# Summing the squares of eight tiles on GpSimd before TensorE's ones-product, in five norm openings of a two-layer decoder trunk

## The diff under test

In the openings of phases 1 to 5 GpSimd adds the eight tiles of squares down to three, in place in `f`: 0+1 and 2+3, then their sum, then 4+5 and 6+7. TensorE multiplies three tiles with ones where it multiplied eight, and waits for each of the three (`sq_sum`). Each addition on GpSimd waits for its square and for a count of `h_ready` (4 for the first, 6 for the second, 8 for the three last). On VectorE six of the eight `low_x` stand ahead of the reciprocal, and two behind it (and behind the four small products, in a mixer phase). Phase 0 stays as it is.

```diff
@@ VectorE, new_h
-                for kk in range(KT):
+                for kk in range(6):
                     low_x(kk)
                 invert(pre_root, bnd + 1, pre_inv, phases[bnd]["t_in"])
...
                     last.then_inc(glow_out, 1)
+                for kk in range(6, KT):
+                    low_x(kk)
@@ GpSimd
+            def add_h_squares(bnd, t0):
+                def add(dst, src, of_h):
+                    pool.wait_ge(sq_ready, 8 * bnd + src + 1)
+                    pool.wait_ge(h_ready, 8 * bnd + of_h)
+                    return pool.tensor_tensor(f[:, dst, t0:T], f[:, dst, t0:T], f[:, src, t0:T], ALU.add)
+                add(0, 1, 4).then_inc(sq_half, 1)
+                add(2, 3, 6).then_inc(sq_half, 1)
+                pool.wait_ge(sq_half, 2 * bnd)
+                add(0, 2, 8).then_inc(sq_sum, 1)
+                add(4, 5, 8).then_inc(sq_sum, 1)
+                add(6, 7, 8).then_inc(sq_sum, 1)
             for ph in phases:
                 bnd, t0 = ph["b"], ph["t_in"]
+                if bnd:
+                    add_h_squares(bnd, t0)
@@ TensorE, opening
-                pe.wait_ge(sq_ready, 8 * bnd + 8)
-                for kk in range(KT):
-                    last = add_tile(4, f[:, kk], t0, kk == 0, kk == KT - 1)
+                if bnd:
+                    for n in range(3):
+                        pe.wait_ge(sq_sum, 3 * (bnd - 1) + n + 1)
+                        last = add_tile(4, f[:, (0, 4, 6)[n]], t0, n == 0, n == 2)
+                else:
+                    pe.wait_ge(sq_ready, KT)
+                    for kk in range(KT):
+                        last = add_tile(4, f[:, kk], t0, kk == 0, kk == KT - 1)
                 last.then_inc(ss_pre, 1)
```

More of the change, by code:

```diff
@@ L266, in trunk @@
         sq_step = sem("sq_step")
+        sq_half = sem("sq_half")
+        sq_sum = sem("sq_sum")
         ss_post = sem("ss_post")
```

## What the kernel has to compute

```python
def rms_norm(x, g):
    xf = x.astype(jnp.float32)
    y = xf * lax.rsqrt(jnp.mean(xf * xf, axis=-1, keepdims=True) + EPS)
    return (y * g.astype(jnp.float32)).astype(x.dtype)
...
for l in range(DEPTH):
    f = swiglu(rms_norm(h, ffn1_pre[l]), ffn1_wg[l], ffn1_wu[l], ffn1_wd[l])
    h = h + FFN_RESID * rms_norm(f, ffn1_post[l])
    a = rms_norm(h, mix_pre[l])
    proj = a @ w_in[l]
    ...
    h = h + rms_norm(mix, mix_post[l])
    f = swiglu(rms_norm(h, ffn2_pre[l]), ffn2_wg[l], ffn2_wu[l], ffn2_wd[l])
    h = h + FFN_RESID * rms_norm(f, ffn2_post[l])
```

## The kernel as it stood

| what | value |
|---|---|
| median of 3 runs | 1043.32 us |
| profiled execution, its own time | 1044.4 us |
| its span | 1042.4 us |
| TensorE clock granted over the span | 0.998 of full |
| TensorE (PE) busy | 1029.1 us, 99% |
| VectorE (DVE) busy | 596.3 us, 57% |
| ScalarE (ACT) busy | 490.1 us, 47% |
| GpSimd (POOL) busy | 249.5 us, 24% |

### One profiled run, no edit

One profiled execution on the slowest core, in us unless ns is written; L12 is line 12 of the kernel. 1 busy time (PEld: TensorE's weight loads), 2 busy tenths in 40 slices (PEclk: granted clock), 3 DMA queues, 4 the chain that ended last, 5 costly groups with the idle time before them and its releaser, 6 DMA issues.

```text
span 1042.4 us, 21511 instructions
## 1 busy us (share of the span) xinstructions
PE 1029.1 (99%) x9090; PEld 993.7 (95%) x9090; DVE 596.3 (57%) x578; ACT 490.1 (47%) x540; POOL 249.5 (24%) x158
## 2 busy tenths in 40 slices
PE   8999999999999999999999999999999999999997
PEld 7999999989999999999989999999899989999886
DVE  5644554378966654454376545533789666555452
ACT  6534443456545633444455443434565555443331
POOL 0333330102501333330103333301034013433300
PEclk9999999999999999999999999999999999999999
DMA  9956436635326555435736553356453357555521
GB/s 273 284 168 189 131 111 197 213 122 163 123 84 200 182 182 170 157 111 175 232 125 205 186 174 126 124 188 212 120 161 124 111 172 226 177 186 191 196 92 40
DMA packets 162322, 172.11 MB, mean 165 GB/s; under 512 B 8620, under 2 KB 149192, under 8 KB 162264
## 3 DMA queue, kind: packets, MB, share of 16 engines
q1 hardware_dynamic: 161816, 170.92, 51.7%
q10 hardware_dynamic: 448, 0.34, 0.1%
HBM read 170.18 MB, written 1.05 MB: 164 GB/s over the span
## 4 chain that ended last, share of the span: by engine, by line
PE 96%; SPq 1%; DMA 1%; DVE 1%; ACT 0%; issue 0%; DVEq 0%
PE ps L1224 24%; PE ps L1226 24%; PE ps L1225 24%; PE ps L1256 2%; PE ps L1241 2%; PE ps L1257 2%; PE ps L1339 2%; PE ps L1356 2%; PE ps L1401 2%; PE ps L1399 2%; PE ps L1400 2%; PE ps L1357 2%; PE ps L1540 1%; PE ps L1283 1%; PE ps L1428 1%; DMA raw<-in_ffn_wu 1%
## 5 line engine op out<-in xcount | busy, mean ns | idle before, releaser
L746 DVE TENSOR_TENSOR w_lo<-raw,w_hi 128x2048 fp32r<-128x2048 f32 (+3 forms) x175 | 382.9, 2191 | 301.2 <-ACT w_hi L494 300.8
L1224 PE MATMUL ps<-x_hi,w_hi 128*128 128x272 f32 (+1 forms) x1568 | 451.2, 288 | 1.9 <-ACT r_pre L562 1.9
L1225 PE MATMUL ps<-x_lo,w_hi 128*128 128x272 f32 (+1 forms) x1568 | 450.3, 287 | 0.0
L1226 PE MATMUL ps<-x_hi,w_lo 128*128 128x272 f32 (+1 forms) x1568 | 450.0, 287 | 0.0
L494 ACT ACTIVATE w_hi<-raw 128x2048 fp32r<-128x2048 f32 (+3 forms) x175 | 313.0, 1791 | 216.4 <-PE ps L1226 159.5
L1224 PEld LDWEIGHTS ps<-x_hi,w_hi 128*128 128x128 f32 x1568 | 296.1, 189 | 3.7 <-issue 2.9
L1225 PEld LDWEIGHTS ps<-x_lo,w_hi 128*128 128x128 f32 x1568 | 295.9, 189 | 0.1
L1226 PEld LDWEIGHTS ps<-x_hi,w_lo 128*128 128x128 f32 x1568 | 295.5, 188 | 0.0
L1144 POOL TENSOR_TENSOR up<-gate,up 128x544 f32<-128x544 f32 (+1 forms) x44 | 59.4, 1351 | 379.1 <-ACT gate L572 379.1
L1147 POOL TENSOR_TENSOR hid_lo<-up,hid_hi 128x544 f32 (+3 forms) x44 | 122.8, 2791 | 46.0 <-ACT hid_hi L576 46.0
L572 ACT ACTIVATE gate<-gate 128x544 f32<-128x544 f32 (+1 forms) x44 | 28.7, 653 | 199.3 <-DVE gate L902 199.3
(11 more groups left out here) (197 smaller groups left out, 1087.0 us busy)
## 6 DMA issues: line engine op xcount, KB each, us to landing
raw<-in_ffn_wg SPq DMA_DIRECT2D x87, 512.0 KB, 4.0
raw<-in_ffn_wu SPq DMA_DIRECT2D x87, 512.0 KB, 5.0
raw<-in_ffn_wd SPq DMA_DIRECT2D x72, 384.0 KB, 3.2
raw<-in_w_in SPq DMA_DIRECT2D x40, 512.0 KB, 4.5
raw<-in_ffn_wd SPq DMA_DIRECT2D x20, 512.0 KB, 4.8
raw<-in_w_out SPq DMA_DIRECT2D x16, 512.0 KB, 4.7
raw<-in_ffn_wd SPq DMA_DIRECT2D x28, 256.0 KB, 3.3
x_tok<-in_x SPq DMA_DIRECT2D x4, 256.0 KB, 4.6
```

What stands on the lines that cost most here:

```text
L746: v_.tensor_tensor(w_lo[:, slot, 0:n], raw[:, slot, 0:n], f32(w_hi[:, slot, 0:n]), ALU.subtract)\
L1224: pe.matmul(out_, wh, xh, start=first, stop=False)
L1225: pe.matmul(out_, wh, xl, start=False, stop=False)
L1226: return pe.matmul(out_, wl, xh, start=False, stop=last)
```

## Forecast, written ahead of the run

TensorE, busy 99% of the span, was taken as the bound. Gains of 0.60 + 0.60 + 0.57 + 2 x 0.48 = 2.7 us (at most 3.0) off a median of 1043.32 gave 1040.6 us, range 1039.7 to 1043.3.

## On the chip

Change in run time: -0.28%.

| | before | after |
|---|---|---|
| median | 1044.24 us (7 runs, 1043.2 to 1045.73) | 1041.59 us (7 runs, 1039.48 to 1041.88) |
| profiled execution, time and span | 1044.4, 1042.4 us | 1041.88, 1039.9 us |
| PE records of matmuls | 9090 | 8890 |
| DVE busy | 596.3 us | 604.0 us |
| POOL busy | 249.5 us | 270.9 us |

The ratio is 0.9972, 95% interval 0.9962 to 0.9982: faster by 0.28%, or 2.9 us, with 1.9 to 4.0 as its bounds; the medians lie 2.65 us apart, where 2.7 was forecast. The text on e9 and e10 says where such differences come from.

A forecast was written before the change was run, and what follows sets the result against it.

The forecast's parts named there:

- What bounds the kernel: Whole kernel: TensorE is busy 99% of the span, so time taken from it counts in full if no other engine is late.
- The gain of the ones-product: Openings of phases 1 to 5: 40 records fewer at 15 ns each, 0.60 us per opening, 0.57 in phase 5.
- The three waits: TensorE's new waits for GpSimd's sums in each opening: cost next to nothing if already met; third tile wanted at 229.03.
- GpSimd's additions: Openings: GpSimd and VectorE take turns on SBUF; third sum ends at 228.6, 0.4 us before TensorE wants it.
- a pair of turns: Among the `x_lo`: one GpSimd turn of 0.6 us plus one VectorE turn of some 0.35, 0.95 us together.
- The push on the additions of `h`: VectorE, openings: additions 0+1 and 2+3 each delay `h` by 0.15 us, so it is complete 0.30 us later.
- VectorE behind it: Six delayed `x_lo` make the reciprocal 0.12 us late; mixers gain 0.48 us each, feed-forward openings lose nothing.
- The two moved `x_lo` at nothing: Two `x_lo` behind the reciprocal cost nothing; without cover, 0.4 us in each of the two mixers.
- Rival 1: Each addition pushes `x_lo` by 0.65 us, so the two mixers gain nothing: 1.8 us gained, 1041.5 us; chance 0.18.
- Rival 2: Each engine holds the port for its whole duration, third sum at 229.3: gain 0.25 us in all, 1043.1 us; chance 0.12.
- the pairs of the prediction: Earlier rows: VectorE's subtraction beside a GpSimd addition ends 0.29 us after it, pushed back by 0.43 to 0.52 us.
- Rival 3: GpSimd gets no turn until six `x_lo` are done; TensorE waits 1.5 us per opening: 4.4 us slower, 1047.7; chance 0.07.

The follow-up runs named there:

- e9: The changed kernel measured again, unaltered, beside the kernel before on one chip: 1040.19 us, ratio 0.9967 to before.
- e10: The changed kernel with ScalarE's copy of `r_pre` moved ahead of the high part of weight unit 3 in phase 0: 1039.22 us, ratio 0.9954 to before.
- e1: The changed kernel without GpSimd's additions, five of eight tiles left out of each sum, all eight `x_lo` ahead of the reciprocal: 1040.94 us, ratio 0.9967 to before.
- e3: The changed kernel with all eight `x_lo` ahead of the reciprocal: 1041.78 us, ratio 0.9983 to before.
- e4: The changed kernel with two further GpSimd additions ahead of the last three, into tiles whose squares are used up: 1048.53 us, ratio 1.0039 to before.
- e8: Against the changed kernel: seven additions as soon as squares are there, TensorE multiplies one tile, fewer `x_lo` ahead of the reciprocal: 1046.84 us, ratio 1.0022 to before.

## Afterwards

### Why the prediction was right, and where it was off

**What bounds the kernel.** Right: TensorE is busy for 99% in both, and e1 shows that the time moves with what is taken from it.

**How near the number came.** The medians are 2.65 us apart where 2.7 was forecast, and that nearness is in part luck: behind phase 0 the two traces differ by 2.9 us (824.0 and 821.1), close to the 3.0 that the prediction gave as the most the change can bring. The 0.24 us that it took off for the two mixers were not lost.

**The gain of the ones-product.** Forecast 0.60 us per opening from 15 ns a record, measured 0.97 - 0.38 = 0.59, and e1 has it alone.

**The three waits.** Right: no wait on GpSimd in the list, and openings with the waits (changed) and with one met at once (e1) are the same to 0.02 us.

**GpSimd's additions.** The turns were read from pairs of other operations. Forecast 0.95 us for a pair of turns, measured 0.91; third sum at 228.6 on the old clock, measured 228.96 - 0.40 = 228.56; six `x_lo` with the delays 2.55 + 1.5 = 4.05 us, measured 4.10. The push on the additions of `h` was over-sized: 0.15 us for each was forecast, 0.06 measured (0.97 and 0.98 for two adds, against 0.92). The first addition begins 0.52 us ahead of VectorE's next `h` (222.93 and 223.45) and lasts 0.78; the 0.26 us in which they overlap cost 0.06.

**VectorE behind it.** Here a term was mis-sized. I put the reciprocal 0.12 us behind the root, and so 0.48 us of gain on each mixer. It came without delay: `h` was complete 0.13 us late rather than 0.30, the first `x_lo` begins 0.08 us before the last `h` is recorded as done (225.98 and 226.06), which the sum left out, and the sixth `x_lo` ended at 230.08, 0.10 us before the reciprocal's start. The mixers gained 0.59 like the others. Over the five openings that is 0.2 us more than the sum said. A second step was off beside it: I held the chain to be the later of the two by 0.1 us ahead of a mixer's spread. In e3 the reciprocal is pushed by 0.62 us and the spread by only 0.57, so TensorE was the later one, by some 0.05 us, and a reciprocal 0.12 us late would have cost 0.07. The trace's spans fell by 2.5 us, because phase 0 was 0.4 us longer in the after trace.

**The two moved `x_lo` at nothing.** Right: they end at 232.73, and e3 shows what they would cost ahead of the reciprocal in the mixers and that the feed-forward room is there.

**The rivals.** Rival 1 (mixers gain nothing) needed a push of 0.65 us for each addition, and it is 0.52 (4.10 us for six `x_lo` that take 2.55 alone, over three); e3 makes the rival's loss happen by another push of its size. Rival 2, each holding the port for its whole duration, would have made the third sum 0.7 us later than it is; the spacing of 0.91 us is less than the 0.77 + 0.42 that it asks for. A shorter window of the changed kernel's timeline shows one meeting by itself:

```profile
226.23 0.88 POOL L1147 TENSOR_TENSOR f<-f 128x272 f32<-128x272 f32 x1 [0.88 <-DVE h L774]
...
226.39 1.01 DVE L762 SCALAR_TENSOR_TENSOR x_lo<-h,par,x_hi 128x272 fp32r<-128x272 f32 x1
```

The addition ends at 227.11 and the `x_lo` at 227.40, 0.29 us later, as in the pairs of the prediction. The Trainium skill (SBUF — State Buffer, section SBUF: two separate sides) says that the shared port pair is an exclusive lock that one of the two engines holds for a whole instruction. The trace agrees that one keeps the other out while `x_lo` and the additions both read SBUF (1.01 us for an `x_lo` that takes 0.50 alone). It does not agree if the hold is the recorded duration: `x_lo` is pushed by 0.52 us, and the addition alone takes 0.77.

Rival 3 (GpSimd shut out by six `x_lo` in a row) did not happen: it got its turn after the first, and one `x_lo` went by for each addition. Its price for lateness was right, as e4 and e8 show from their own lateness.

**The level.** The forecast of 1040.6 us stood on a median of three. Sorted by mean granted clock, the executions of before that ran beside the experiments have a median of 1044.9 us at 0.998 (40 runs) and 1042.74 at 0.999 and 1.000 (24 runs; 14 more lie at 0.995 to 0.997); those of the changed kernel 1041.59 at 0.998 (9 runs) and 1039.68 at 0.999 and above (7 runs). Within a level the difference is 3.3 and 3.1 us, near the 2.9 of the openings; a median of a few runs sits wherever the levels happen to fall.

### What to carry to other kernels

Where one engine is busy all the time, look for work of it that an idle engine can shrink ahead of it, and count three distances in the trace before doing it: when the input of the last piece is there, when the busy engine wants the result, and what the helper's meetings push on the chain that follows. Place the helper's work where the neighbour reads PSUM, and move what isn't wanted yet behind the link that is. Stop at the piece that hangs on the last input: five additions were free, a sixth and seventh were not. When whole times scatter by more than the effect, compare the length of the changed stretch between two marks on the same engine.

### What the runs showed of the hardware that I had not expected

- In these traces two engines that keep each other out on SBUF take turns even against six queued operations: a GpSimd addition that takes 0.77 us alone takes 0.91 us among the `x_lo`, and pushes them by 0.5 us. Beside additions of `h` it pushes a pair from 0.91 to 1.44 us.
- The scatter of this kernel's traces comes from phase 0 alone: behind it equal kernels agree to 0.1 us over 821 us. A good part of it is the granted clock behind some 2 us of idle TensorE: in six traces it is at the 1.2 GHz level for most of 4 us (0.57 and 0.58 in two stretches of 2 us of the changed kernel's), which loses 1.7 us, and in five others it stays at 1.00 there. Whether the executions that were not traced lose it in the same place is not shown.
